# Forgetting attention on one core: transposes, value products and logits of two steps in one block on the tensor engine, then their projection products

## The diff under test

On TensorE an iteration now takes two steps. Before, iteration n transposed step n - 4, took the logits of steps n and n + 1 (n even), and its projection pieces; iteration n + 1 transposed step n - 3, took the value products of steps n - 8 and n - 7, and its pieces. Now both transposes come first, then the value products, then the logits, then all the pieces of both iterations. ScalarE keeps its order; only the copy of a finished output comes one iteration earlier. VectorE is unchanged.

```diff
-                for n in range(N + 8):
-                    if 4 <= n < N + 4:
-                        k, st = n - 4, fox_steps[n - 4]
-                        b = 5 + k % 2
+                for n in range(0, N + 8, 2):
+                    for k in (n - 4, n - 3):
+                        if not 0 <= k < N:
+                            continue
+                        st, b = fox_steps[k], 5 + k % 2
                         claim(b)
                         pe.wait_ge(vector_out, vector_at.find("fox", "p", k))
                         for j in range(st["w"] // P):
                             m = nc.tensor.transpose(bank[b][:, j * P:(j + 1) * P], ...)
                         m.then_inc(tensor_out, tensor_at.next("fox", "t", k))
                         reader[b] = (SCALAR, ("fox", "pt", k))
-                    for x in ((0, 2) if n == 0 else (n,) if n % 2 == 0 and 4 <= n < N else ()):
-                        pair_logits(x)
-                    if n % 2 and n >= 9:
-                        pair = [(n - 9, fox_steps[n - 9]), (n - 8, fox_steps[n - 8])]
+                    if n >= 8:
+                        pair = [(n - 8, fox_steps[n - 8]), (n - 7, fox_steps[n - 7])]
 ...
+                    for x in ((0, 2) if n == 0 else (n,) if 4 <= n < N else ()):
+                        pair_logits(x)
                     between(n)
+                    between(n + 1)
 ...
 # ScalarE
-                    if n >= 9 and fox_steps[n - 9]["last"]:
-                        st = fox_steps[n - 9]
-                        act.wait_ge(tensor_out, tensor_at.find("fox", "pv", n - 9))
+                    if 8 <= n < N + 8 and fox_steps[n - 8]["last"]:
+                        st = fox_steps[n - 8]
+                        act.wait_ge(tensor_out, tensor_at.find("fox", "pv", n - 8))
                         A(MIX[:, st["dst"], :], bank[st["ob"]][:], ACT.Copy)...
```

More of the change, by code:

```diff
@@ L746, in paired_attention @@
                                 m = nc.tensor.matmul(bank[st["ob"]][st["side"], st["oc"]:st["oc"] + P], st["v"][j], st["ts"][:, j * P:(j + 1) * P], start=j == 0, stop=j == J - 1)
-                        m.then_inc(tensor_out, tensor_at.next("fox", "pv", n - 8))
-                        tensor_at.mark("fox", "pv", n - 9)
+                        m.then_inc(tensor_out, tensor_at.next("fox", "pv", n - 7))
+                        tensor_at.mark("fox", "pv", n - 8)
                         if pair[1][1]["last"]:
                             reader[pair[1][1]["ob"]] = (SCALAR, ("fox", "o", pair[1][1]["o"]))
+                    for x in ((0, 2) if n == 0 else (n,) if 4 <= n < N else ()):
+                        pair_logits(x)
                     between(n)
+                    between(n + 1)
             def mlstm():
```

## The computation

```python
def forgetting_attention(q, k, v, f_pre):
    F = jnp.cumsum(jax.nn.log_sigmoid(f_pre.astype(jnp.float32)), axis=-1)
    def block(i):                       # FOX_QBLOCK = 128 queries, all heads
        ...
        logits = einsum('bhqd,bhkd->bhqk', qb, k) * scale + fq[..., :, None] - F[..., None, :]
        logits = where(kpos[None, :] <= qpos[:, None], logits, -inf)
        p = softmax(logits, axis=-1)
        return einsum('bhqk,bhkd->bhqd', p, v)

def even_mixer(x, w_in, b_in, ml_norm, w_out):
    u = x @ w_in + b_in
    ...
    h_ml = sigmoid(mo) * h_ml
    h_fx = forgetting_attention(heads(fq, 8), heads(fk, 8), heads(fv, 8), ff)
    return concatenate([h_ml, h_fx], axis=-1) @ w_out
```

## The kernel as it stood

| | before |
|---|---|
| time, median of 3 | 2175.53 us (2174.11 to 2177.61) |
| the profiled execution: its own time | 2177.96 us |
| its span | 2176.2 us |
| PE (TensorE matmul) busy | 2133.0 us, 98% |
| DVE (VectorE) busy | 1282.4 us, 59% |
| ACT (ScalarE) busy | 916.8 us, 42% |
| 184 to 254 us of the span, PE busy | 9.92, 9.10, 9.88, 10.00, 8.07, 9.89 and 7.57 us of each 10 us |
| the same, ACT busy | 4.51, 6.92, 6.64, 5.46, 6.99, 5.88 and 8.69 us |

### Profiler output for the unedited kernel

The page is one execution under the profiler, slowest core; times in us unless marked ns, Lnnn a source line. Parts: engine busy times, 40 slices in busy tenths (PEclk is TensorE's granted clock), DMA queues, the critical chain, the costliest instruction groups (busy, mean ns, idle before and its releaser), DMA issues.

```text
span 2176.2 us, 26662 instructions
## 1 busy us (share of the span) xinstructions
PE 2133.0 (98%) x10600; PEld 1730.0 (79%) x10608; DVE 1282.4 (59%) x1965; ACT 916.8 (42%) x1549; POOL 101.1 (5%) x155
## 2 busy tenths in 40 slices
PE   8999999999999999999999999999999999999998
PEld 7866688888888758888888878777787888888887
DVE  6445475555437767655543749456777657555534
ACT  4135553334326556333342642354444645333421
POOL 0000031000000003200000000000012200000000
PEclk9999999999999999999999999999999999999999
DMA  5312123333322203332333322212222023333332
GB/s 202 95 59 78 51 95 97 97 97 116 97 87 98 77 30 118 98 97 96 117 98 95 124 80 88 78 29 79 87 72 74 2 78 99 96 98 97 117 97 76
DMA packets 50954, 194.00 MB, mean 89 GB/s; under 512 B 5648, under 2 KB 5648, under 8 KB 49808
## 3 DMA queue, kind: packets, MB, share of 16 engines
q1 hardware_dynamic: 50832, 192.30, 27.7%
HBM read 188.09 MB, written 4.19 MB: 88 GB/s over the span
## 4 chain that ended last, share of the span: by engine, by line
PE 89%; DVE 5%; ACT 4%; issue 1%; DMA 0%; ACTq 0%; DVEq 0%
PE bank L398 27%; PE bank L400 26%; PE bank L399 26%; PE bank L972 2%; PE bank L698 1%; ACT arena L1250 1%; DVE small L1868 1%; PE bank L676 1%; ACT whi L1145 1%; PE bank L687 0%; PE bank L613 0%; DVE arena L1986 0%; DVE xs L1863 0%; PE bank L770 0%; PE bank L942 0%
## 5 line engine op out<-in xcount | busy, mean ns | idle before, releaser
L398 PE MATMUL bank<-xs,whi 128*128 128x512 f32 (+2 forms) x1992 | 772.0, 388 | 12.9 <-DVE xs L2202 7.5
L400 PE MATMUL bank<-xs,wlo 128*128 128x512 f32 (+2 forms) x1992 | 751.2, 377 | 0.0
L399 PE MATMUL bank<-xs,whi 128*128 128x512 f32 (+2 forms) x1992 | 750.8, 377 | 0.0
L1842 DVE TENSOR_TENSOR wlo<-ring,whi 128x1024 fp32r<-128x1024 f32 x333 | 415.3, 1248 | 295.8 <-ACT whi L1145 295.5
L1145 ACT ACTIVATE whi<-ring 128x1024 fp32r<-128x1024 f32 x333 | 350.7, 1055 | 261.2 <-DMA ring<-stream 261.1
L398 PEld LDWEIGHTS bank<-xs,whi 128*128 128x128 f32 x1992 | 376.2, 189 | 96.9 <-issue 12.2
L400 PEld LDWEIGHTS bank<-xs,wlo 128*128 128x128 f32 x1992 | 375.8, 189 | 69.8
L399 PEld LDWEIGHTS bank<-xs,whi 128*128 128x128 f32 x1992 | 376.4, 189 | 67.5 <-issue 2.9
L398 PE MATMUL bank<-whi,xs 128*128 128x512 f32 (+1 forms) x808 | 315.4, 390 | 2.0 <-issue 2.0
L399 PE MATMUL bank<-wlo,xs 128*128 128x512 f32 (+1 forms) x808 | 312.0, 386 | 0.0
L400 PE MATMUL bank<-whi,xs 128*128 128x512 f32 (+1 forms) x808 | 312.0, 386 | 0.0
(11 more groups left out here) (363 smaller groups left out, 1766.5 us busy)
## 6 DMA issues: line engine op xcount, KB each, us to landing
ring<-stream SPq DMA_DIRECT2D x333, 512.0 KB, 3.6
arena<-gains SPq DMA_DIRECT2D x5, 1024.0 KB, 5.6
arena<-xt SPq DMA_DIRECT2D x4, 512.0 KB, 6.0
arena<-xn SPq DMA_DIRECT2D x1, 2048.0 KB, 8.6
kept<-arena SPq DMA_DIRECT2D x1, 2048.0 KB, 7.2
arena<-kept SPq DMA_DIRECT2D x1, 2048.0 KB, 8.1
out<-arena SPq DMA_DIRECT2D x4, 512.0 KB, 2.6
con<-consts SPq DMA_DIRECT2D x1, 744.0 KB, 11.3
```

Of the source, the lines that this page charges most:

```text
L398: nc.tensor.matmul(out, ah, bh, start=first, stop=False)
L399: nc.tensor.matmul(out, ah, bl, start=False, stop=False)
L400: return nc.tensor.matmul(out, al, bh, start=False, stop=last)
L1842: V.tensor_tensor(wlo[:, v % SLOTS, :], ring[:, v % SLOTS, :], whi[:, v % SLOTS, :], ALU.subtract).then_inc(wlo_done, 1)
```

## Forecast, written ahead of the run

TensorE, busy 98% of the span, was taken to set the time. Waits of 10 + 8 us, minus 1.2 us of saved returns and 1 us of existing waits, gave about +16 us: 2191 us, between 2182 and 2199 us.

## On the chip

Change in run time: +1.1%.

| | before | after |
|---|---|---|
| time, median | 2176.57 us (2174.11 to 2179.12, 4 runs) | 2201.64 us (2199.9 to 2203.17, 4 runs) |
| ratio | | 1.0111, 95% interval 1.01 to 1.0123 |
| the profiled execution: time, span | 2177.96 us, 2176.2 us | 2203.17 us, 2201.4 us |
| start of the last value product in the profiled execution | 261.2 us | 286.1 us |

The change makes the kernel 25.1 us slower. Up to the first logits the traces agree within 0.6 us; the attention's last value products begin 24.9 us later, so the whole loss lies in this one stage.

The account below looks back on a forecast made before the run.

Parts of the forecast that it names:

- TensorE sets the time, and nothing behind the stage takes up a delay: Whole kernel: TensorE is busy 98% of the span, and nothing behind this stage would take up a delay of it.
- The serial chain that becomes exposed: Between logits and the next block's second transpose: maximum, exponential, copy, twice; 5.0 us around steps 20 and 21, split included.
- predicted wait of 3.2 us: Steps 20 and 21: only two pieces (1.5 us) and a short transpose (0.2 us) lie beside the 5.0 us chain.
- That of 4.4 us around step 24: Weight split in iteration 24: TensorE waits 4.4 us, as more ScalarE work stands in that chain.
- That of 2.5 us: Weight split in iteration 8: it acts like the one around steps 20 and 21, and TensorE waits 2.5 us.
- The waits of the other blocks: Eight or so other blocks: chains of 2.4 to 3.3 us against 1.5 to 2.2 us of products, together about 8 us.
- The sum of the waits: The touched stage: 10 us plus 8 us of waits, less 1 us of waits that TensorE has there already.
- The returns to wide products saved: Where both steps of a pair have products, one return from narrow matmuls falls away: 12 places at 0.1 us, 1.2 us.
- short idle stretches may lower its clock and add a little: TensorE's clock in the stage: short idle stretches may lower it and add a little; no size given.

Follow-up runs that it names:

- the larger filling: Changed kernel plus 6, 7 and 4 overwritten 128x512 matmuls of constants before the transposes of steps 18, 22 and 28; 2198.95 us, ratio 1.0104 against the kernel before.
- the smaller one: Changed kernel plus 3, 4 and 2 overwritten 128x512 matmuls of constants before the transposes of steps 18, 22 and 28; 2195.08 us, ratio 1.0083 against the kernel before.

## Looking back

### Why the prediction was right in direction and too small

The main cause of the 25 us: in the new order TensorE has only the projection pieces and one transpose to do between the logits of a block and the second transpose of the next. That transpose needs a bank which ScalarE empties behind both exponentials of those logits. TensorE waits 16.6 us for these copies, where it waited 0.8 us, and behind four waits of 1.7 to 3.9 us (three of them for these copies) its granted clock falls to 0.50 to 0.57, for some 31 us in all. With the order on TensorE as changed, but both copies ahead of both exponentials on ScalarE, these waits were gone and the kernel took 2178.54 us, ratio 1.0003: the whole loss was gone.

- "TensorE sets the time, and nothing behind the stage takes up a delay": right. The last value products came 24.9 us later, the end 25 us later.
- The serial chain that becomes exposed, and its length of 5.0 us around steps 20 and 21: right, 5.0 us again. The predicted wait of 3.2 us there measured 3.11 us. That of 4.4 us around step 24 measured 0.25 + 3.94 us. That of 2.5 us, ascribed to the weight split in iteration 8, did not show: no transpose waited for a copy there. TensorE waited 1.72 us for another bank, that of the output gate's projection, and this wait was the same with the split one iteration later.
- The waits of the other blocks, about 8 us together: 9.3 us measured, of which 3.6 us stand in the last block with logits, where no projection pieces are left to hide the chain and 2.2 us of other work of ScalarE stand ahead of the second exponential. The chain there was put at 2.4 to 3.3 us, though the terms given for it add up to 2.6 to 3.0; measured were 2.6 to 3.3 us, and 4.2 us in that last block.
- The sum of the waits, 17 us more idle time once those of before were taken off: the idle time of the stage grew by 14.9 us. The waits for the copy grew by 15.8 us and those for the bank of the output gate's projection by 2.2 us, while 3.1 us of other waits were no longer there. This term held. The kernel whose three longest waits were filled with added work, so that its clock was full except near 200 us, lay 18 us above the one before, inside the predicted range.
- The returns to wide products saved, 1.2 us: the runs agree with it, without showing it singly. With the same order but without the waits for the copy TensorE was busy 78.06 us in the stage, before the change 79.43 us, both at a clock of 0.96. The gain was given back in idle time (10.8 against 8.1 us), mainly waits for a finished output's copy.
- The step that failed: "short idle stretches may lower its clock and add a little". That term stood in the sum with nothing, and it was 11 us: with the order of the changed kernel TensorE was busy 89.41 us in the stage with the waits, and 78.06 us without them. So 14.9 us of idle time and 11.4 us of slower matmuls, less 1.4 us saved, make the 24.9 us; 11 us more on the forecast of 2191 us would have given 2202 us. The profile before already held a price, in the timeline of PE:

```profile
249.26 0.72 PE L398 MATMUL bank<-whi,xs 128*128 128x512 f32 x1 [2.03 <-issue]
249.77 0.63 PE L399 MATMUL bank<-wlo,xs 128*128 128x512 f32 x1
250.20 0.63 PE L400 MATMUL bank<-whi,xs 128*128 128x512 f32 x1
...
253.93 0.39 PE L399 MATMUL bank<-wlo,xs 128*128 128x512 f32 x1
254.16 0.40 PE L400 MATMUL bank<-whi,xs 128*128 128x512 f32 x1
```

Behind an idle stretch of 2.03 us the six products start some 0.43 us apart instead of 0.23 us, which costs 1.2 us. The forecast put waits of 3 and 4 us into the same stage and still left this out of its sum. Filling three of the waits with useless matmuls took 6.6 us off the time, with full clock behind them; moving three weight splits out of the chain took 6.1 us of waits away, and 10 us of time.

The Trainium skill, in "TensorE: Matmul & The Clock Gate", section "HAM oscillation — how this bites in real kernels", describes a kernel in which waits for transfers between bursts of matmuls let the clock fall back, so that each next burst begins slow. The trace agrees, with waits for another engine: value products of 1.98 us instead of 1.09 us behind the wait of 3.11 us.

### What to carry to other kernels

When stages of a software pipeline are regrouped, write down for each buffer the work that lies between the instruction that starts the chain and the one that needs the buffer back, and compare it with the length of that chain; here 0.6 to 2.7 us of work stood against chains of 2.6 to 6.5 us wherever a wait showed. The order on the helping engine is as much a part of it: the copies ahead of the exponentials removed the whole loss without touching TensorE. And count a wait on TensorE twice: once as idle time, and once as the slower matmuls behind it, at the price that a row of the same profile shows.

### What the runs showed of the hardware that was not expected

- Added work made the kernel faster: 8.5 us of overwritten matmuls in three waits brought 2201.64 us down to 2195.08 us, since the granted clock stayed at 1.00 instead of 0.50 to 0.57.
- A low clock followed waits as short as 1.7 us, but not always. In the kernel before the change the stretch from 180 to 186 us, with waits of 1.5 and 1.0 us just ahead of it, ran at 0.72; in the changed kernel it ran at 1.00 behind the same waits. Waits of 2.17 us near 238 us were followed by half speed with the larger filling (0.80 us for the first product) and by full speed with the smaller one (0.50 us). What exactly decides it stays open; in a forecast it needs a range.
- Low clock and waits partly hide each other. Near 200 us eight transposes at half speed took 2.01 us, and no wait for the copy showed between them. So the waits of a slow stretch can't simply be added to the price of its clock.
- A matmul of 128x512 with plain float32 constants took 0.90 us in two records, while a 128x512 product of the projections starts every 0.23 us.
